# Fourteen gate tiles and the ssd up-projection as split-half products, with one of the adds moved to GpSimd

## The chip, the cores and the metric

One Trainium2 chip; the program runs on 8 cores (two dies of four), each with its own share of the tokens and no exchange between cores. The time of a run is the device time of the slowest core, in microseconds (us). The profile shows one execution on the slowest core. Two versions are told apart here from about 2% on.

## The reference, cut to what matters

One layer of a hybrid encoder, in float32, on two sequences of 256 and 1024 tokens, width 1024:

```
proj = rms_norm(x) @ w_in                       # q k v u v_g z xBC dt gates
y_a = window_attention(q, k, v, ...)            # width 512
y_b = spatial_gating(u, v_g, ...)               # width 512
y_c = ssd_branch(z, xBC, dt, ...)               # width 1024, ends in an rms norm per group of 512
gt = sigmoid(gates).reshape(b, s, 3, 1024)
merged = gt[0]*(y_a @ w_up_attn) + gt[1]*(y_b @ w_up_gmlp) + gt[2]*(y_c @ w_up_ssd)
h = x + merged @ w_out
out = h + square(relu(rms_norm(h) @ w_ff1)) @ w_ff2
```

## The kernel before, in words

Each core owns 172 tokens (OWN); activations lie with the features on the 128 partitions and the tokens along the row. All weights are cut into 146 tiles of 128 output features by 1024 inputs (512 KB), numbered 0 to 145 in the order of KINDS: B, x, gv, u, C, k, v, q (22 to 25), z (26 to 33), gate (34 to 57), ab (58 to 65: attention and gmlp up-projection in one tile), c (66 to 73: the ssd up-projection), out (74 to 81), ff1 (82 to 113), ff2 (114 to 145). A tile is 8 products, one for each block k of 128 inputs, summed in one bank of PSUM.

There are three ways to multiply a tile on TensorE (PE):

- whole (L369): raw f32 weights by raw f32 tokens, 172 columns. The profile shows two matmul records for each product. So are u, C, q, z, gate, ab, c and out multiplied.
- products (L373 to L375): three products of split halves, for the wide tiles at the start.
- crossed (L380 and L382): weights and tokens are both held as a high half (rounded to fp32r) and a low half (the rest). One matmul takes the high weights by both halves of the tokens (344 columns), a second the low weights by the high tokens (172 columns). The sum of bank columns 0 to 171 and 172 to 343 is the result. So are ff1 and ff2 multiplied.

A tile that is split (SPLIT) needs helpers. ScalarE (ACT) writes the high half of its weights (high_half, L797), VectorE (DVE) the low half (low_half, L1093), both for tile n+2 in their step n. There are 3 buffers of halves (NPART) and 6 of raw weights (NRAW). For a crossed tile ScalarE also copies the second half of the bank to SBUF (copy_cross, L805), and VectorE adds that to the first half (add_cross, L1305).

Each engine runs an order written out by hand, a loop over n. PE's step n multiplies tile n and then does small work of other branches. Step n of ScalarE and VectorE reads tile n-1 out of its bank first, then makes the halves for tile n+2, then does what is listed for that n: attention scores, softmax, exponentials of the ssd branch, norms. All engines work strictly in that order. Late tiles share three banks, so tile n waits (bank_free) until tile n-3 has been read out by VectorE. Raw weights are loaded by SP in tile order: tile n waits for the buffer of tile n-6, which is free when that tile's low half is written (split tiles) or its products are done (others).

Places that the change touches:

- ScalarE's steps 38 to 54 hold, in order: the copies of the attention's turned probabilities for the first half of the queries (copy_probs, L947, steps 39 to 42), the reading of the first attention result and the fourth round of ssd exponentials (step 43), the exponentials of the second half (44, 45), eight scalings of probabilities (46, L1012), copy_probs again (49 to 52), the large exponential of grown (51), Silu of z (52), Sigmoid of 16 gates (54).
- PE's steps 38 to 41 and 48 to 51 turn probabilities, 39 to 42 and 49 to 52 multiply them by the values (L563, which waits for copy_probs), 39 to 42 make the second scores (L537), and from 52 on y_products(n-52) follow each tile.
- VectorE copies a raw gate tile out of its bank (L1312). For a c tile it multiplies the bank by the gate into part (L1335) and adds part to merged (L1337). The ssd result y is scaled by its norm in steps 59 and 65 (L1473), four blocks each.
- The first two c tiles are multiplied side by side, k by k, each k waiting for its block of y.
- GpSimd (POOL) adds part to merged for the ab tiles (L1507), and works on y in steps 53 to 60.

Of the kernel before, what the change touches and what calls it, by code (L numbers as in the profile page):

```python
# [25 lines left out]
P = 128  # L26
# [44 lines left out]
SPLIT = {n: m for m, n in enumerate(n for n, (kind, _) in enumerate(TILES) if kind in ("B", "x", "gv", "k", "v", "ff1", "ff2"))}  # L71
SPLIT_TILES = list(SPLIT)
CROSSED = [n for n, (kind, i) in enumerate(TILES) if kind == "ff1" or kind == "ff2" and i % 4 == 3]
# [3 lines left out]
def build_program():  # L77
# [12 lines left out]
    with ExitStack() as ctx:  # L90
# [49 lines left out]
        with ExitStack() as s2:  # L140
            kT, vT = sb("kT", [P, HALO], F32, s2), sb("vT", [P, HALO], F32, s2)
            gv, q = sb("gv", [P, G, GVW], F32, s2), sb("q", [P, G, OWN], F32, s2)
            with ExitStack() as s3:
# [11 lines left out]
                with ExitStack() as s4:  # L155
                    bias = sb("bias", [P, HEADS, 344], F32, s4)
                    S = sb("scores", [P, HEADS, KEYS], F32, s4)
                    edge_rows, probs_T = sb("edge_sb", [HPAD, 2, KEYS], F32, s4), sb("probs_T", [KB, 2, 3 * HALF], F32, s4)
                    v_tok, stat = sb("v_tok", [KB, 2, 3, P], F32, s4), sb("stat", [HALF, 2, 5, HEADS], F32, s4)
                    other = sb("other", [HALF, 8, HALF], F32, s4)  # L160
                with ExitStack() as s4:
                    grown = sb("grown", [P, 2, KD, OWN], F32, s4)
                    y, y_cross = sb("y", [P, KD, OWN], F32, s4), sb("y_cross", [P, 2, 2, OWN], F32, s4)
                    y_root = sb("y_root", [P, SG, OWN], F32, s4)
            with ExitStack() as s3:
# [25 lines left out]
        (evacuated, conv_mid, conv_left, conv_done, conv_ready, own_kept, turned, b_taken, xw_ready, own_turned, state_full,  # L191
         state_read) = (sem(n) for n in (
             "evacuated", "conv_mid", "conv_left", "conv_done", "conv_ready", "own_kept", "turned", "b_taken", "xw_ready",
# [3 lines left out]
        (table_ok, bias_full, bias_copied, bias_out, bias_spread) = (sem(n) for n in (  # L197
            "table_ok", "bias_full", "bias_copied", "bias_out", "bias_spread"))
# [9 lines left out]
        (dt_floor, dt_log, bias_ready, seg_ready, seg_exp, seg_cb, pair_added, grown_in, grown_exp, y_full, y_crossed, y_step, y_skip, y_added, y_gated, y_sq, y_sq_added,  # L208
         y_summed, y_logged, y_rooted, y_normal, z_ready, gate_ready) = (sem("s_" + n) for n in (
             "dt_floor", "dt_log", "bias_ready", "seg_ready", "seg_exp", "seg_cb", "pair_added", "grown_in", "grown_exp", "y_full", "y_crossed", "y_step", "y_skip",  # L210
# [4 lines left out]
             "squared", "hid_high", "hid_low", "out_step", "out_ok"))  # L215
        out_stored = [sem(f"out_stored{s}") for s in range(2)]
# [80 lines left out]
        with nc.Block() as block:  # L297
            @block.sync
            def _(sp):
# [31 lines left out]
                for n in range(3, NTILES):  # L331
# [6 lines left out]
                    if n == FIRST["q"] + 4:  # L338

                        sp.wait_ge(unit_full, FIRST["q"] - NALL)  # L340
                        sp.wait_ge(bias_spread, 16)
# [22 lines left out]
                sp.wait_ge(bias_out, 16)  # L364

            @block.tensor
            def _(pe):
# [200 lines left out]
                def y_products(f):  # L568
# [6 lines left out]
                    else:  # L575
                        pe.wait_ge(y_step, f - 1)
# [102 lines left out]
                for n in range(NALL, FIRST["ab"]):  # L679
# [47 lines left out]
                def late_operand(kind, k):  # L727

                    pe.wait_ge({"c": y_normal, "out": c_added, "ff1": hg_low}[kind], k + 1)
# [59 lines left out]
            def _(act):  # L789
# [77 lines left out]
                def silu(n):  # L867
                    act.wait_ge(conv_done, n + 1)
# [23 lines left out]
                for n in range(3, NALL + 5):  # L892
# [14 lines left out]
                    if n == 7:  # L907
                        act.wait_ge(bias_out, 16)
                        act.dma_start(bias_rows_d, bias_row_d.rearrange("(o h) r -> o (h r)", o=1).to_broadcast([P, HEADS * 512])
                                      ).then_inc(bias_spread, 16)  # L910
# [39 lines left out]
                for n in range(NALL + 5, NTILES + 1):  # L950
# [79 lines left out]
                    if n in EXPONENTS:  # L1030
# [3 lines left out]
                        for i2, (d, _, to) in enumerate((whole_part(g, t), half_part(g, t))):  # L1034
# [4 lines left out]
                            last.then_inc(seg_exp, 1)  # L1039
                    if n == 52:  # L1040
# [11 lines left out]
                    if 54 <= n < 58 or 59 <= n < 63:  # L1052
# [8 lines left out]
                        act.activation(sq_ring[:, f % 2] if f % 4 else sq_total[:], y[:, f], ACT.Square).then_inc(y_sq, 1)  # L1061
                    if n in (58, 64):
# [16 lines left out]
            def _(dve):  # L1079
# [15 lines left out]
                def evacuate(n):  # L1095

                    to = raw[:, n % 2]
                    if n >= 2:
                        dve.wait_ge(conv_done, n - 1)
# [7 lines left out]
                def taps(n):  # L1107
                    c, src, to = channel(n), raw[:, n % 2], conv[:, n % 2, 0:TX]
                    dve.wait_ge(conv_mid, n + 1)
                    dve.scalar_tensor_tensor(to, src[:, 0:TX], conv_wb[:, 0, c:c + 1], to, ALU.mult, ALU.add).then_inc(conv_left, 1)  # L1110
                    dve.wait_ge(conv_left, n + 1)
                    dve.scalar_tensor_tensor(to, src[:, 2:TX + 2], conv_wb[:, 2, c:c + 1], to, ALU.mult, ALU.add).then_inc(conv_done, 1)
# [195 lines left out]
                for n in range(NALL + 5, NTILES + 1):  # L1308
                    kind, i = TILES[n - 1]
                    if kind in ("u", "q", "z", "gate"):  # L1310
# [18 lines left out]
                    elif kind == "c":  # L1329
                        dve.wait_ge(gate_ready, 2)  # L1330
                        tile_done(dve, n - 1)
# [22 lines left out]
                    elif kind == "ff2" and i % 4 == 3:  # L1354
# [8 lines left out]
                        dve.tensor_tensor(h[:, f], h[:, f], t, ALU.add).then_inc(out_ok, 1)  # L1363
                    if n + 2 < NTILES:
# [32 lines left out]
                    if n in (23, 24):  # L1397
# [4 lines left out]
                                          u[:, 2 * j:2 * j + 2], ALU.mult).then_inc(mix_read, 1)  # L1402
                    if n == 27:
# [45 lines left out]
                    if 53 <= n < 61:  # L1449
# [5 lines left out]
                        if f >= 2:  # L1455
                            dve.wait_ge(y_added, f - 1)
                        dve.tensor_tensor(y_cross[:, f % 2], ps[:, A[f % 2], 0:2 * OWN].rearrange("p (d t) -> p d t", d=2), grown[:, :, f],
                                          ALU.mult).then_inc(y_crossed, 1)
                        dve.wait_ge(y_crossed, f + 1)
                        dve.tensor_tensor(y[:, f], ps[:, M[f % 2], 0:OWN], y_cross[:, f % 2, 0], ALU.add).then_inc(y_step, 1)  # L1460
                        dve.wait_ge(y_step, f + 1)
                        dve.scalar_tensor_tensor(y[:, f], x_own[:, f], d_col[:, f:f + 1], y[:, f], ALU.mult, ALU.add).then_inc(y_skip, 1)
# [168 lines left out]
```

## Time and profile before

| what | us |
|---|---|
| three runs: median, lowest, highest | 543.53, 543.27, 620.71 |
| the profiled execution: its time | 543.02 |
| its span on the slowest core, core 5 (cores 539.2 to 541.5) | 541.5 |
| PE busy of the span | 527.2 (97%) |
| VectorE, ScalarE, GpSimd busy | 315.7, 248.7, 62.1 |

The span runs from the first to the last instruction of a core; the time holds 1.5 us around it. A busy PE is one with matmuls in flight, not one at its peak: what counts is how far apart equal matmuls start, and where PE stands idle. In a row of a timeline, the first number is the start, the second the length, the bracket the idle time of that engine just before and what ended it.

### The profile page before, as it was taken

The numbers are of one execution on the slowest core, as the hardware profiler recorded it, in microseconds if no ns is written. First come the engines' busy times: TensorE is split into PE (matmuls) and PEld (weight loads), VectorE is DVE, ScalarE is ACT, GpSimd is POOL, SyncE is SP. The second block draws the span as 40 slices with busy tenths as digits, with TensorE's granted clock in tenths as the row PEclk, the third lists the DMA queues.
The fourth block names the chain that finished last, engine by engine and source line by source line (L and its number), as shares of the span: only waits on it lengthen the run. The fifth ranks groups of instructions, "written<-read, shape, count | busy, mean of one in ns | idle before, by whom it ended". The sixth has DMA issues, their size and how long they took to land.

```text
span 541.5 us, 10649 instructions; the slowest of 8 cores (539.2 to 541.5 us)
## 1 busy us (share of the span) xinstructions
PE 527.2 (97%) x3670; PEld 503.4 (93%) x3670; DVE 315.7 (58%) x556; ACT 248.7 (46%) x440; POOL 62.1 (11%) x78
## 2 busy tenths in 40 slices
PE   6999998999999999999999999999999999999996
PEld 4879988999999999988979988999999999999996
DVE  3876676435644215668847124633369888766663
ACT  4965325322323136551917470410257777645541
POOL 0001000000000000000000012410144555400000
PEclk9999998999999999999999999999999999999999
DMA  8960112118004527787644953468778777777770
GB/s 200 291 236 1 40 45 76 41 40 134 22 2 132 181 77 226 169 255 229 223 140 152 237 209 120 153 205 278 236 246 273 248 244 240 248 253 236 248 216 15
DMA packets 28801, 92.32 MB, mean 170 GB/s; under 512 B 4259, under 2 KB 7651, under 8 KB 28364
## 3 DMA queue, kind: packets, MB, share of 16 engines
q1 hardware_dynamic: 27756, 87.22, 51.6%
q10 hardware_dynamic: 992, 4.41, 3.9%
q8 instruction: 31, 0.51, 0.4%
q14 instruction: 22, 0.18, 0.1%
HBM read 90.85 MB, written 2.86 MB: 173 GB/s over the span
## 4 chain that ended last, share of the span: by engine, by line
PE 89%; DVE 4%; DMA 2%; issue 2%; ACT 2%; SPq 1%; ACTq 0%; DVEq 0%
PE ps L369 29%; PE ps L380 18%; PE ps L382 7%; PE ps L373 7%; PE ps L374 7%; PE ps L375 7%; PE ps L436 4%; DMA stage<-in_x_T 2%; PE ps L563 1%; PE ps L537 1%; PE ps L583 1%; PE ps L420 1%; PE ps L578 1%; PE ps L549 1%; PE ps L605 1%
## 5 line engine op out<-in xcount | busy, mean ns | idle before, releaser
L1093 DVE TENSOR_TENSOR w_lo<-w_raw,w_hi 128x1024 fp32r<-128x1024 f32 x78 | 95.4, 1223 | 31.2 <-ACT w_hi L797 31.0
L797 ACT ACTIVATE w_hi<-w_raw 128x1024 fp32r<-128x1024 f32 x78 | 82.1, 1054 | 51.3 <-PE ps L375 27.1
L369 PE MATMUL ps<-xo,w_raw 128*128 128x172 f32 (+1 forms) x672 | 104.0, 311 | 0.0
L369 PEld LDWEIGHTS ps<-xo,w_raw 128*128 128x128 f32 x672 | 98.8, 189 | 5.5 <-issue 5.3
L380 PE MATMUL ps<-hg,w_hi 128*128 128x344 f32 x256 | 69.7, 355 | 0.2 <-DVE ff_t L1305 0.2
L380 PE MATMUL ps<-hidden,w_hi 128*128 128x344 f32 x256 | 69.2, 353 | 0.0
L382 PE MATMUL ps<-hg,w_lo 128*128 128x172 f32 x256 | 61.9, 242 | 0.0
L382 PE MATMUL ps<-hidden,w_lo 128*128 128x172 f32 x256 | 61.9, 242 | 0.0
L373 PE MATMUL ps<-xh,w_hi 128*128 128x428 f32 (+1 forms) x128 | 46.4, 363 | 5.2 <-DVE xr L1156 2.7
L373 PE MATMUL ps<-xr,w_hi 128*128 128x300 f32 x160 | 48.5, 303 | 1.3 <-DVE xr L1156 1.3
L382 PEld LDWEIGHTS ps<-hg,w_lo 128*128 128x128 f32 x256 | 49.0, 191 | 0.0
L382 PEld LDWEIGHTS ps<-hidden,w_lo 128*128 128x128 f32 x256 | 48.9, 191 | 0.0
L380 PEld LDWEIGHTS ps<-hg,w_hi 128*128 128x128 f32 x256 | 48.1, 188 | 0.6 <-issue 0.4
L375 PE MATMUL ps<-xr,w_hi 128*128 128x300 f32 x160 | 48.2, 301 | 0.0
L380 PEld LDWEIGHTS ps<-hidden,w_hi 128*128 128x128 f32 x256 | 48.1, 188 | 0.0
L374 PE MATMUL ps<-xr,w_lo 128*128 128x300 f32 x160 | 48.1, 301 | 0.0
L374 PE MATMUL ps<-xh,w_lo 128*128 128x428 f32 (+1 forms) x128 | 45.1, 353 | 0.0
L375 PE MATMUL ps<-xh,w_hi 128*128 128x428 f32 (+1 forms) x128 | 45.0, 351 | 0.0
L1516 POOL TENSOR_TENSOR hidden<-ff_t,hidden 128x172 fp32r<-128x172 f32 x32 | 35.6, 1112 | 34.5 <-ACT hidden L1076 34.5
L373 PEld LDWEIGHTS ps<-xr,w_hi 128*128 128x128 f32 x160 | 30.2, 188 | 1.9 <-issue 1.7
L373 PEld LDWEIGHTS ps<-xh,w_hi 128*128 128x128 f32 x128 | 24.5, 192 | 7.3 <-issue 6.7
L374 PEld LDWEIGHTS ps<-xr,w_lo 128*128 128x128 f32 x160 | 30.1, 188 | 0.1
(252 smaller groups left out, 816.4 us busy)
## 6 DMA issues: line engine op xcount, KB each, us to landing
w_raw<-in_w_tiles SPq DMA_DIRECT2D x144, 512.0 KB, 4.7
decay<-s_ac_rows ACTq DMA_DIRECT2D x4, 516.0 KB, 7.0
s_bias_rows<-s_bias_row ACTq DMA_DIRECT2D x1, 2048.0 KB, 16.1
stage<-in_x_T SPq DMA_DIRECT2D x3, 514.0 KB, 10.5
xin_more<-in_x_T SPq DMA_DIRECT2D x3, 514.0 KB, 13.7
grown<-s_ac_pairs SPq DMA_DIRECT2D x2, 688.0 KB, 12.0
w_mix_sb<-in_w_mix SPq DMA_DIRECT2D x1, 1032.0 KB, 10.3
bias<-s_bias_rows SPq DMA_DIRECT2D x1, 1026.0 KB, 8.4
```

Of the source, the lines that this page charges most:

```text
L369: return pe.matmul(out, w_raw[:, n % NRAW, k], x, start=first, stop=last)
L373: pe.matmul(out, w_hi[:, s, k], x_hi, start=first, stop=False)
L374: pe.matmul(out, w_lo[:, s, k], x_hi, start=False, stop=False)
L375: return pe.matmul(out, w_hi[:, s, k], x_lo, start=False, stop=last)
L380: pe.matmul(bank[:, 0:2 * OWN].rearrange("p (i t) -> p i t", i=2), w_hi[:, s, k], x_both, start=first, stop=False, skip_group_check=True)
L382: return pe.matmul(bank[:, 0:OWN], w_lo[:, s, k], x_both[:, 0], start=False, stop=last, skip_group_check=True)
L420: mm = pe.transpose(ps[:, M[t // 4], P * (t % 4):P * (t % 4 + 1)], src[:, start:start + P], IDENT)
L436: mm = pe.matmul(ps[:, M[2], P * d:P * (d + 1)], b_tok[:, j // 4, d, t], xw[:, j % 2, t], start=t == tiles[0], stop=t == tiles[-1])
L537: pe.matmul(ps[0:HALF, A[e % 2], 0:KEYS], q[rows, pair, HALF * i:HALF * i + HALF], kT[rows, HALF * i:HALF * i + KEYS], start=True, stop=Tr ...
L797: act.activation(w_hi[:, m % NPART], w_raw[:, n % NRAW], ACT.Identity).then_inc(w_high, 1)
L1093: dve.tensor_tensor(w_lo[:, s], w_raw[:, n % NRAW], w_hi[:, s].bitcast(F32), ALU.subtract).then_inc(w_low, 1)
L1516: pool.tensor_tensor(hidden[:, 1, i], ff_t[:, i % 2], hidden[:, 0, i].bitcast(F32), ALU.subtract).then_inc(hid_low, 1)
```

## The change

Tiles 40 to 44 and 49 to 57 (PAIRED: gates 6 to 10 and 15 to 23) and the eight c tiles are multiplied as crossed instead of whole. Gate tiles 45 to 48 stay raw, and so do the first six. This brings with it:

- 22 more high halves of weights on ScalarE and 22 low halves on VectorE, 22 copy_cross on ScalarE; VectorE's copy of a gate becomes add_cross, which waits for ScalarE.
- The tokens' halves: xo_pair (128 x 1376), high on ScalarE in step 24, low on VectorE in step 26; y_pair, eight blocks of 172, high on ScalarE in steps 60 and 65, low on VectorE in steps 62 and 65. The second scaling of y moves from VectorE's step 65 to its step 64.
- For a c tile VectorE does add_cross and the multiplication by the gate; the add to merged goes to GpSimd. The first out tiles wait for that add, the c tiles for the low halves of y.
- Raw buffers of the 22 tiles become free at their low half, not at the end of their products.
- Some semaphores are merged into others with adjusted counts (conv_left and conv_done into conv_step, y_crossed, y_step and y_skip into y_step, bias_spread into bias_out); their waits stay the same.

```diff
+PAIRED = [*range(40, 45), *range(49, 58)]
-SPLIT = {... if kind in ("B", "x", "gv", "k", "v", "ff1", "ff2"))}
+SPLIT = {... if kind in ("B", "x", "gv", "k", "v", "c", "ff1", "ff2") or n in PAIRED)}
-CROSSED = [n ... if kind == "ff1" or kind == "ff2" and i % 4 == 3]
+CROSSED = [n ... if n in PAIRED or kind in ("c", "ff1") or kind == "ff2" and i % 4 == 3]
# PE
+                    if n in PAIRED:
+                        pe.wait_ge(operand_low, 1)
...
+                        elif n in PAIRED:
+                            mm = crossed(bank, n, k, xo_pair[:, :, k], first, last)
...
+                    if kind == "c":
+                        pe.wait_ge(operand_low, 1 + k + 1)
...
-                    if kind == "ff1":
-                        return crossed(bank, n, k, hg[:, :, k], k == 0, k == KD - 1)
+                    if n in CROSSED:
+                        return crossed(bank, n, k, {"c": y_pair, "ff1": hg}[kind][:, :, k], k == 0, k == KD - 1)
# ScalarE
+                    if n == 24:
+                        act.wait_ge(rows_out, 48)
+                        act.activation(xo_pair[:, 0], xo[:, :, 1:OWN + 1], ACT.Identity).then_inc(operand_high, 1)
+                    if n in (60, 65):
+                        for f in (range(4) if n == 60 else range(4, KD)):
+                            act.wait_ge(y_normal, f + 1)
+                            act.activation(y_pair[:, 0, f], y[:, f], ACT.Identity).then_inc(operand_high, 1)
# VectorE
-                    if kind in ("u", "q", "z", "gate"):
+                    if n - 1 in PAIRED:
+                        add_cross(n - 1, gates[:, i], unit_read)
+                    elif kind in ("u", "q", "z", "gate"):
...
-                        tile_done(dve, n - 1)
                         dve.wait_ge(ab_added, KD)
...
-                        dve.tensor_tensor(part[:, i % 2], bank_of(n - 1)[:, 0:OWN], gates[:, 2 * KD + i], ALU.mult).then_inc(unit_read, 1)
+                        add_cross(n - 1, part[:, i % 2], unit_read)
                         read_out(dve, n - 1)
-                        dve.tensor_tensor(merged[:, i], merged[:, i], part[:, i % 2], ALU.add).then_inc(c_added, 1)
+                        dve.tensor_tensor(part[:, i % 2], part[:, i % 2], gates[:, 2 * KD + i], ALU.mult).then_inc(c_gated, 1)
...
+                    if n in (62, 65):
+                        for f in (range(4) if n == 62 else range(4, KD)):
+                            dve.wait_ge(operand_high, f + 2)
+                            dve.tensor_tensor(y_pair[:, 1, f], y[:, f], y_pair[:, 0, f].bitcast(F32), ALU.subtract).then_inc(operand_low, 1)
...
+                    if n == 26:
+                        dve.wait_ge(operand_high, 1)
+                        dve.tensor_tensor(xo_pair[:, 1], xo[:, :, 1:OWN + 1], xo_pair[:, 0].bitcast(F32), ALU.subtract).then_inc(operand_low, 1)
...
-                    if n in (59, 65):
-                        g = n // 65
+                    if n in (59, 64):
+                        g = n // 64
# GpSimd
+                    if kind == "c":
+                        pool.wait_ge(ab_added, KD)
+                        pool.wait_ge(c_gated, i + 1)
+                        pool.tensor_tensor(merged[:, i], merged[:, i], part[:, i % 2], ALU.add).then_inc(c_added, 1)
```

## Rows read from the trace of the kernel before

**Rows 1.** The page's first part: busy time, share of the span, instructions.

```profile
PE 527.2 (97%) x3670; PEld 503.4 (93%) x3670; DVE 315.7 (58%) x556; ACT 248.7 (46%) x440; POOL 62.1 (11%) x78
```

**Rows 2.** Whom PE waited for: us in total, times, longest.

```profile
PE ps L373 <- DVE stage L1102: 2.5, 2, 2.2
...
PE ps L380 <- DVE ff_t L1305: 0.2, 1, 0.2
```

**Rows 3.** PE's timeline: values, six gate tiles, turning, the c and out tiles.

```profile
272.37 0.87 PE L563 MATMUL ps<-probs_T,v_tok 114*64 114x86 f32 x12
...
287.91 14.31 PE L369 MATMUL ps<-xo,w_raw 128*128 128x172 f32 x96
302.05 0.61 PE L549 MATMUL ps<-masks_sb,scores 86*114 86x86 f32 x6
302.50 2.54 PE L369 MATMUL ps<-xo,w_raw 128*128 128x172 f32 x16
...
360.30 18.83 PE L369 MATMUL ps<-y,w_raw 128*128 128x172 f32 x128
378.96 18.83 PE L369 MATMUL ps<-merged,w_raw 128*128 128x172 f32 x128
```

**Rows 4.** Stretches of ff1 and ff2: PE, PEld, DVE, ACT, POOL busy, clock, DMA.

```profile
404.00:467.00 63.00, 62.81 (x463) 62.44 (x462) 55.77 (x92) 46.66 (x88) 33.03 (x30) 1.00 0.78 254
467.00:535.00 68.00, 68.00 (x506) 68.00 (x505) 45.34 (x55) 34.32 (x41) 2.33 (x2) 1.00 0.68 215
```

**Rows 5.** Groups of the page: busy, mean ns of one, idle before.

```profile
L1093 DVE TENSOR_TENSOR w_lo<-w_raw,w_hi 128x1024 fp32r<-128x1024 f32 x78 | 95.4, 1223 | 31.2 <-ACT w_hi L797 31.0
L797 ACT ACTIVATE w_hi<-w_raw 128x1024 fp32r<-128x1024 f32 x78 | 82.1, 1054 | 51.3 <-PE ps L375 27.1
```

**Rows 6.** The tile cross: duration min, median, max in ns.

```profile
L805 ACT ACTIVATE cross<-ps x40: 296/316/317, 401.9 to 537.2; 128x172 f32<-128x172 f32 x40
```

**Rows 7.** ScalarE's timeline, steps 25, 39, 43 and 46.

```profile
230.75 0.87 ACT L989 ACTIVATE v_tok<-ps 114x384 f32<-114x384 f32 x2 [3.23 <-PE ps L516]
...
270.44 0.64 ACT L947 ACTIVATE probs_T<-ps 114x258 f32<-114x258 f32 x2
...
287.33 0.46 ACT L1017 ACTIVATE yab<-ps 128x344 f32<-128x344 f32 x1 [3.58 <-PE ps L563]
...
297.74 3.87 ACT L1012 ACTIVATE scores<-scores,stat 86x342 f32<-86x342 f32 x8 [0.66 <-DVE stat L1301]
```

**Rows 8.** VectorE's timeline, the scores of step 40.

```profile
274.74 0.93 DVE L1420 TENSOR_TENSOR scores<-ps,bias 86x342 f32<-86x342 f32 x2 [1.85 <-PE ps L537]
...
276.45 0.86 DVE L1284 TENSOR_REDUCE stat<-scores 86x2 f32<-86x684 f32 x1
```

**Rows 9.** VectorE's timeline, its work on y in steps 54 and 55.

```profile
322.64 0.52 DVE L1457 TENSOR_TENSOR y_cross<-ps,grown 128x344 f32<-128x344 f32 x1 [1.01 <-PE ps L583]
...
326.58 0.52 DVE L1457 TENSOR_TENSOR y_cross<-ps,grown 128x344 f32<-128x344 f32 x1 [1.08 <-PE ps L583]
...
327.95 0.33 DVE L1468 TENSOR_TENSOR sq_total<-sq_total,sq_ring 128x172 f32<-128x172 f32 x1
```

**Rows 10.** VectorE's timeline, the second scaling of y and the first c tile.

```profile
358.56 1.60 DVE L1473 SCALAR_TENSOR_TENSOR y<-y,ssd_g_sb,y_root 128x172 f32<-128x172 f32 x4
...
365.01 0.34 DVE L1335 TENSOR_TENSOR part<-ps,gates 128x172 f32<-128x172 f32 x1 [4.04 <-PE ps L369]
```

**Rows 11.** The timeline of all engines near 394.6 us, two rows.

```profile
394.59 1.22 DVE L1093 TENSOR_TENSOR w_lo<-w_raw,w_hi 128x1024 fp32r<-128x1024 f32 x1
394.61 1.60 POOL L1512 TENSOR_TENSOR sq_total<-sq_total,sq_ring 128x172 f32<-128x172 f32 x1 [1.78 <-ACT sq_ring L1073]
```

**Rows 12.** A stretch after PE's longest wait; columns as in Rows 4.

```profile
92.00:95.00 3.00, 3.00 (x10) 2.80 (x9) 3.00 (x4) 1.25 (x1) 0.00 (x0) 0.50 0.00 0
```

**Rows 13.** Spans and mean granted clock of two of the eight cores.

```profile
core 5: 541.5 us, clock 0.995
core 7: 540.3 us, clock 1.000
```

More of the change, by code:

```diff
@@ L69 @@
 NALL = FIRST["gv"]
-SPLIT = {n: m for m, n in enumerate(n for n, (kind, _) in enumerate(TILES) if kind in ("B", "x", "gv", "k", "v", "ff1", "ff2"))}
+PAIRED = [*range(40, 45), *range(49, 58)]
+SPLIT = {n: m for m, n in enumerate(n for n, (kind, _) in enumerate(TILES) if kind in ("B", "x", "gv", "k", "v", "c", "ff1", "ff2") or n in PAIRED)}
 SPLIT_TILES = list(SPLIT)
-CROSSED = [n for n, (kind, i) in enumerate(TILES) if kind == "ff1" or kind == "ff2" and i % 4 == 3]
+CROSSED = [n for n, (kind, i) in enumerate(TILES) if n in PAIRED or kind in ("c", "ff1") or kind == "ff2" and i % 4 == 3]
 NRAW, NPART, NX = 6, 3, 8
@@ L160, in build_program @@
                     other = sb("other", [HALF, 8, HALF], F32, s4)
+                    xo_pair = sb("xo_pair", [P, 2, KD, OWN], F32R, s4)
                 with ExitStack() as s4:
@@ L196, in build_program @@
             "dt_added", "dt_chain", "dt_step", "dt_act", "sums_full", "rows_full", "sums_exp", "rows_read", "rows_out", "w_step", "w_ready"))
-        (table_ok, bias_full, bias_copied, bias_out, bias_spread) = (sem(n) for n in (
-            "table_ok", "bias_full", "bias_copied", "bias_out", "bias_spread"))
+        (table_ok, bias_full, bias_copied, bias_out) = (sem(n) for n in (
+            "table_ok", "bias_full", "bias_copied", "bias_out"))
         (unit_full, unit_read, b_copied, part_full) = (sem(n) for n in ("unit_full", "unit_read", "cross_copied", "part_full"))
@@ L363, in _ @@
                 sp.wait_ge(rows_out, 48)
-                sp.wait_ge(bias_out, 16)
+                sp.wait_ge(bias_out, 32)
             @block.tensor
@@ L727, in late_operand @@
                 def late_operand(kind, k):
-                    pe.wait_ge({"c": y_normal, "out": c_added, "ff1": hg_low}[kind], k + 1)
+                    if kind == "c":
+                        pe.wait_ge(operand_low, 1 + k + 1)
+                    elif kind == "out":
+                        pe.wait_ge(c_added, k + 1)
+                    else:
+                        pe.wait_ge(hg_low, k + 1)
                 def late_product(n, k):
                     kind, bank = TILES[n][0], bank_of(n)
-                    if kind == "ff1":
-                        return crossed(bank, n, k, hg[:, :, k], k == 0, k == KD - 1)
+                    if n in CROSSED:
+                        return crossed(bank, n, k, {"c": y_pair, "ff1": hg}[kind][:, :, k], k == 0, k == KD - 1)
                     return whole(bank[:, 0:OWN], n, k, (y if kind == "c" else merged)[:, k], k == 0, k == KD - 1)
@@ L1109, in taps @@
                     dve.wait_ge(conv_mid, n + 1)
-                    dve.scalar_tensor_tensor(to, src[:, 0:TX], conv_wb[:, 0, c:c + 1], to, ALU.mult, ALU.add).then_inc(conv_left, 1)
-                    dve.wait_ge(conv_left, n + 1)
-                    dve.scalar_tensor_tensor(to, src[:, 2:TX + 2], conv_wb[:, 2, c:c + 1], to, ALU.mult, ALU.add).then_inc(conv_done, 1)
+                    dve.scalar_tensor_tensor(to, src[:, 0:TX], conv_wb[:, 0, c:c + 1], to, ALU.mult, ALU.add).then_inc(conv_step, 1)
+                    dve.wait_ge(conv_step, 2 * n + 1)
+                    dve.scalar_tensor_tensor(to, src[:, 2:TX + 2], conv_wb[:, 2, c:c + 1], to, ALU.mult, ALU.add).then_inc(conv_step, 1)
                 def take_b(g):
@@ L1457, in _ @@
                         dve.tensor_tensor(y_cross[:, f % 2], ps[:, A[f % 2], 0:2 * OWN].rearrange("p (d t) -> p d t", d=2), grown[:, :, f],
-                                          ALU.mult).then_inc(y_crossed, 1)
-                        dve.wait_ge(y_crossed, f + 1)
+                                          ALU.mult).then_inc(y_step, 1)
+                        dve.wait_ge(y_step, 3 * f + 1)
                         dve.tensor_tensor(y[:, f], ps[:, M[f % 2], 0:OWN], y_cross[:, f % 2, 0], ALU.add).then_inc(y_step, 1)
-                        dve.wait_ge(y_step, f + 1)
-                        dve.scalar_tensor_tensor(y[:, f], x_own[:, f], d_col[:, f:f + 1], y[:, f], ALU.mult, ALU.add).then_inc(y_skip, 1)
+                        dve.wait_ge(y_step, 3 * f + 2)
+                        dve.scalar_tensor_tensor(y[:, f], x_own[:, f], d_col[:, f:f + 1], y[:, f], ALU.mult, ALU.add).then_inc(y_step, 1)
                     if 55 <= n < 58 or 60 <= n < 63:
```

23 lines of the change are left out of this document (13 added, 10 removed).

## The prediction

> **What bounds the kernel now.** I read the page's busy shares first: PE 97%, VectorE 58%, ScalarE 46% [rows 1]. The reader is to see that PE is the bound on average and the helpers have room on average, which says nothing yet of a single stage. Next, whom PE waited for: its longest wait, 2.2 us, is on VectorE in the first third; in the whole stretch of gates, ab, c and out there is no wait at all, and one of 0.2 us in ff1 [rows 2]. So in the changed stretch the time is PE's own pace, a faster tile is worth its full difference, and every wait that the change brings in costs its full length. Third, the timelines of ScalarE and VectorE beside PE's there, for who can keep up once each tile needs them.
>
> **What PE gains.** Six raw gate tiles start at 287.91 and the next work at 302.05: 14.14/6 = 2.357 us each. Eight raw c tiles take 378.96 - 360.30 = 18.66: 2.333 each [rows 3]. A crossed tile is 16 matmuls; ff1 shows 463 in 62.81 us busy, 2.170 a tile, ff2 506 in 68.00, 2.150 [rows 4]; I take 2.165. Gates: 14 x 0.192 = 2.7 us; c: 8 x 0.168 = 1.3. Together -4.0 (from 22 x (2.333 - 2.170) = -3.6 to 22 x (2.357 - 2.150) = -4.6).
>
> **What the helpers must add, on average.** ScalarE: 22 x (1.054 + 0.316) = 30 us of high halves and bank copies; VectorE: 22 x 1.223 = 27 us of low halves [rows 5, 6]. Spread over gates and c that fits. It isn't spread: ScalarE's order is fixed, a high half stands at its step's start behind all of the step before, and VectorE in turn stands in its low half until the high one is there. I follow the order step by step.
>
> **Tokens' halves of the gates.** 1376 columns, by width 1.42 us on ScalarE and 1.64 on VectorE [rows 5]. ScalarE in step 25 was idle for 3.23 us [rows 7], so its part is covered; VectorE's lies before a wait for the norms of q and k. I take 0 (0 to 1.6 where that cover is gone).
>
> **Tiles 40 to 44.** In step 39 ScalarE began copy_probs at 270.44 without idling [rows 7], being late from eight scalings. Now the high halves of 40 and 41 stand before it: 2 x 1.054 us later, about 272.65, finished at 273.3. PE wanted it at 272.37 [rows 3], and can start on its first half: a wait of about 0.7. VectorE, which waits in the low half of 40 to 271.6, then has per step the scores and their maximum (274.74 to 277.31 = 2.57 [rows 8]), 1.22 and a sum of 0.34: 4.2 to 4.3 with gaps, against 4.5 for PE's step (2.17 and 2.3 of attention). It keeps up, late. Some of the gain on 40 to 42 is eaten: 0.6 in all (0 to 1.1).
>
> **Tile 49.** This is the main cost. From 287.33 ScalarE is in one chain: reading the first attention result, 16 exponentials, eight more, then from 297.74 eight scalings to 301.61, idle in between only 0.66 for VectorE's reciprocal [rows 7]. High_half(49) is the first thing of step 47, right behind. With the bank copies of 43 and 44 (0.3 each) in the chain the scalings end at about 302.1; high half to 303.2, low half to 304.5. PE has done tiles 43 to 48 (two crossed, four raw, about 0.3 us earlier than before) and one turning, and is ready at about 302.15 where it began at 302.50 [rows 3]. Wait: 2.4 us (2.0 to 2.8; the chain's length is fixed, so little is open). Behind VectorE's standing low half are the read-outs of tiles 47 and 48; PE needs those only for tiles 50 and 51, after it.
>
> **What the wait does to PE's clock.** After the 2.2 us wait of [rows 2] the granted clock was 0.50, the lower level of 1.2 GHz, for the whole stretch of 92 to 95 us [rows 12], some 3.3 us in all. That loses about 1.6 us. It doesn't strike every core: core 5 has a mean clock of 0.995, core 7 of 1.000, and it is 1.2 us shorter [rows 13]. The new wait is longer than that one, and the slowest of eight cores sets the time, so I add 1.5 (0 to 1.7).
>
> **Tiles 50 to 57.** VectorE from y_cross to the last add of a step: 326.58 to 328.28 = 1.70, every 3.94 us [rows 9]. With add_cross and low half it needs 3.3 to 3.5, against PE's 3.86 - 0.19 = 3.67. ScalarE's lumps (exponential of grown, Silu, Sigmoid) hold the bank copies up by 1 to 2 us, but a bank is wanted two tiles later. Cover is 1 us at the tightest; I take 0 (0 to 1.5).
>
> **The c tiles.** The four scalings of y, 1.60 us, ended just before c began [rows 10]; a step earlier, they leave room for the low halves (four times some 0.3). Cost 0 (0 to 0.4). Tiles 66 and 67 end together, and ScalarE stands in copy_cross(66) until then, with high_half(69) behind it. So 69's halves take 0.1 + 0.32 + 1.05 + 1.22 = 2.7 us from there, and PE does only tile 68 in that time, 2.17: wait 0.5. Later steps of VectorE cost 0.34 + 0.44 + 1.22 = 2.0, under 2.17. The add moved to GpSimd took 1.60 us where it lay beside a low half, which itself stayed at 1.22 [rows 11]; even so it fits in 2.17. At the end, copy, sum, product and GpSimd's add make 1.5 to 2.7 us, and out needs the last block only after 14 raw products, 4.1 us: 0.
>
> By the Trainium skill (SBUF - State Buffer, "SBUF: two separate sides") a VectorE instruction with two SBUF inputs and a GpSimd instruction that reads SBUF exclude each other, and the one that starts first keeps the other out for its whole length. This speaks against moving the add beside the low halves; the row agrees as far as GpSimd came second there. Were it always GpSimd that is first, the sum would grow as in the third rival below.
>
> **The sum.** -4.0 + 0.6 + 2.4 + 0.5 + 1.5 = +1.0 us. Against the profiled execution, 543.02 (span 541.5 and 1.5 around it), that is 544.0; the median of the runs is 0.51 above that execution, so 544.5. Loads start earlier, as raw buffers are freed at the low half; PE waits for none now, so I count nothing.
>
> **The rivals.**
> 1. The clock doesn't fall on the slowest core: 544.5 - 1.5 = 543.0. For: core 7 [rows 13]. Against: each of eight cores can fall, and the slowest counts.
> 2. The weights of 49 are in time, and the gain remains: 543.5 - 4.0 + 0.6 + 0.5 = 540.6. It needs ScalarE's chain to run some 2.4 us faster than its rows; for it, only that attention starts a little earlier; against, the fixed order.
> 3. Slower: VectorE becomes the bound in c. If GpSimd's add starts first and the low half has to wait out its own part (1.60 - 1.22, about 0.4 [rows 11]), VectorE's step is 2.0 + 0.4 = 2.4 against 2.165; it decides from 2.165 on. Tile 69 waits 0.4 longer, and four more tiles some 0.25 each: +1.4, so 545.9. Against: the low half follows the product on VectorE at once wherever its high half is ready, so it is mostly first.
> That the split pace isn't reached (xo_pair's columns are contiguous, as hg's) would cost at most the 4.0 and is in the remainder.
>
> **How the numbers follow.** Forecast 0.50, rival 1 0.18, rival 2 0.13, rival 3 0.12, anything else 0.07. The range takes in all of them with the bounds of the pace and of the waits: 540.2 to 546.6. About 2% (10.9 us) is what a measurement of this kernel tells from no change; the gain is capped at 4.6 us, so faster by that 0.01; slower by that would need three times the waits that I find, 0.03; within, 0.96.
>
> **What the changed profile would show.** PE's waits list gains a wait on w_lo of 2 to 3 us at tile 49, after the eight scalings; one of about 0.7 on probs_T near 272; one of about 0.5 at tile 69. After the first, a stretch at a granted clock of 0.50. Gate and c tiles show 344-column and 172-column pairs every 0.27 us. VectorE's idle time before low_half(49) is about 5 us, ended by ScalarE. The prediction is wrong if tile 49 starts without a wait, if the y steps grow beyond 3.9 us (ScalarE's lumps reach PE through the banks), or if PE waits at each c tile.

## The result: 0.7% slower, above the range

The changed kernel took 547.72 us (median of five runs, 546.95 to 549.07). Its time is 1.0072 of that of the kernel before, with a 95% interval of 1.0057 to 1.0086: some 3.9 us slower, where 1.0 was forecast. (In some executions of any kernel a die runs at a lower clock and some per cent longer; these are left out of every ratio here.) The direction and "within 2%" held; the size did not, and 547.7 lies above the range (540.2 to 546.6). The profiled execution took 547.72, with a span of 546.2 on core 0.

First the spans of the cores after the change [rows 13]. The eight lie between 540.0 and 546.2 us, where those before lay between 539.2 and 541.5: what the change costs differs from core to core.

```profile
core 0: 546.2 us, clock 0.994
...
core 5: 540.0 us, clock 0.997
```

The page's first part after the change [rows 1], and of its groups those that were to grow [rows 5]:

```profile
PE 525.9 (96%) x3670; PEld 501.4 (92%) x3670; DVE 344.2 (63%) x587; ACT 278.8 (51%) x493; POOL 73.7 (13%) x86
...
L1115 DVE TENSOR_TENSOR w_lo<-w_raw,w_hi 128x1024 fp32r<-128x1024 f32 x100 | 122.6, 1226 | 45.4 <-ACT w_hi L812 45.2
L812 ACT ACTIVATE w_hi<-w_raw 128x1024 fp32r<-128x1024 f32 x100 | 104.9, 1053 | 59.4 <-PE ps L381 27.1
```

ScalarE grew by 30.1 us and VectorE by 28.5, as worked out (30 and 27). What the sum of the helpers' work doesn't tell is where PE waits. The views here are of core 0, the slowest. Its waits (us in total, times, longest), to be read against [rows 2]:

```profile
PE ps L386 <- DVE part L1327: 2.9, 2, 1.9
PE ps L379 <- DVE stage L1124: 2.6, 2, 2.4
PE ps L386 <- DVE gates L1336: 2.4, 1, 2.4
...
PE ps L386 <- DVE ff_t L1327: 0.6, 2, 0.3
PE ps L569 <- ACT probs_T L962: 0.4, 1, 0.4
```

The line of stage was there before. The lines of gates, of part and of probs_T are new, and that of ff_t has become a longer one. (A wait is put down to the read-out that freed the bank, the instruction just ahead of the low half on VectorE; the next views show that the low half itself was late.) PE's timeline has them in place, answering to [rows 3]: the start, the length, and in the bracket the wait before it.

```profile
273.30 0.90 PE L569 MATMUL ps<-probs_T,v_tok 114*64 114x86 f32 x12 [0.41 <-ACT probs_T L962]
...
302.08 0.61 PE L555 MATMUL ps<-masks_sb,scores 86*114 86x86 f32 x6
305.05 0.40 PE L386 MATMUL ps<-xo_pair,w_hi 128*128 128x344 f32 x1 [2.36 <-DVE gates L1336]
...
369.17 0.40 PE L386 MATMUL ps<-y_pair,w_hi 128*128 128x344 f32 x1 [0.96 <-DVE part L1327]
...
375.60 0.55 PE L386 MATMUL ps<-y_pair,w_hi 128*128 128x344 f32 x1 [1.92 <-DVE part L1327]
```

The waits of 2.36 (tile 49) and 0.41 (values) were forecast at 2.4 and 0.7. The one of 0.96 (tile 69) was forecast at 0.5. The one of 1.92 us at 375.60 (tile 71) was not forecast at all. ScalarE's timeline tells the two large ones apart [rows 7]:

```profile
302.32 2.94 ACT L812 ACTIVATE w_hi<-w_raw 128x1024 fp32r<-128x1024 f32 x3
...
372.96 1.06 ACT L812 ACTIVATE w_hi<-w_raw 128x1024 fp32r<-128x1024 f32 x1 [4.28 <-DMA w_raw<-in_w_tiles]
```

At 302.32 it came straight from the eight scalings, without idling: late by its order. At 372.96, the high half of tile 71, it had stood for 4.28 us, and what ended that was a weight load. SP's queue shows what had been put ahead of it, x_res (688 KB, for the out tiles), among the weights of the c tiles:

```profile
359.64 0.64 SPq L363 DMA_DIRECT2D x_res<-in_x_T  x1
361.86 17.53 SPq L313 DMA_DIRECT2D w_raw<-in_w_tiles  x9
```

VectorE and, in a fence of its own, GpSimd. The first row answers to the idle 5 us that were forecast before low_half(49); the second to the steps of [rows 9], where a lump of ScalarE kept one read-out back by 1.66 us and PE waited for nothing; the rest to [rows 10, 11]:

```profile
303.46 1.23 DVE L1115 TENSOR_TENSOR w_lo<-w_raw,w_hi 128x1024 fp32r<-128x1024 f32 x1 [4.78 <-ACT w_hi L812]
...
328.44 0.34 DVE L1327 TENSOR_TENSOR gates<-ps,cross 128x172 f32<-128x172 f32 x1 [1.66 <-ACT cross L820]
...
358.38 1.61 DVE L1503 SCALAR_TENSOR_TENSOR y<-y,ssd_g_sb,y_root 128x172 f32<-128x172 f32 x4
359.91 0.32 DVE L1348 TENSOR_TENSOR merged<-ps,gates 128x172 f32<-128x172 f32 x1
...
367.30 1.61 DVE L1115 TENSOR_TENSOR w_lo<-w_raw,w_hi 128x1024 fp32r<-128x1024 f32 x1 [0.17 <-ACT w_hi L812]
369.52 1.22 DVE L1115 TENSOR_TENSOR w_lo<-w_raw,w_hi 128x1024 fp32r<-128x1024 f32 x1
```

```profile
367.28 0.56 POOL L1541 TENSOR_TENSOR merged<-merged,part 128x172 f32<-128x172 f32 x1 [2.64 <-DVE part L1360]
369.75 1.41 POOL L1541 TENSOR_TENSOR merged<-merged,part 128x172 f32<-128x172 f32 x1 [1.92 <-DVE part L1360]
```

Last, two stretches in the order of [rows 4] (busy of PE, PEld, VectorE, ScalarE, GpSimd, the clock, the DMA share, GB/s), about the wait at tile 71 [rows 12]:

```profile
372.00:376.00 4.00, 2.08 (x15) 1.91 (x15) 1.78 (x4) 2.65 (x5) 0.12 (x1) 0.96 0.86 292
376.00:380.00 4.00, 4.00 (x21) 4.00 (x20) 2.88 (x5) 1.24 (x2) 2.80 (x2) 0.61 0.76 246
```

The granted clock fell after that wait, to a mean of 0.61 over four microseconds: part of them at the lower level of 1.2 GHz. After the wait at tile 49 it stayed at full on this core.

From the starts of PE's first matmuls of each stage, core 5 before against core 0 after (us):

| stage | before | forecast | after | all eight cores after |
|---|---|---|---|---|
| turning of step 38 to the turning of step 48 | 32.60 | -0.36 | -0.42 | -0.42 |
| to the first ab tile | 36.2 | +2.2 | +0.8 | +0.8 on four, +2.3 on four |
| ab | 22.0 | 0 | +0.4 | +0.35 to +0.4 |
| c | 18.7 | -0.85 | +3.5 | -0.2 to +3.8 |
| out | 18.55 | 0 | 0.0 | 0.0 |
| ff1 | 70.3 | 0 | +0.4 | +0.4 |

(The turning of step 48 is the one just ahead of tile 49. Forecast, from the prediction's terms: five tiles x 0.192 less 0.6; nine x 0.192 against 2.4 and 1.5; eight x 0.168 against 0.5.) On the four cores where the clock fell after tile 49 only one stage is far off, and it is the one that was to gain: c. On core 0 the stage up to ab is also 1.4 under the forecast, as the clock fell in c instead.

### The profile page after: what moved, and what is told of

Same layout as the page of the kernel before. It is cut to its first block, busy times and chain, and to the rows that moved or that the text cites. A ratio compares the mean times of both kernels' runs of the same rounds, so it can differ in the third digit from the quotient of the medians.

```text
span 546.2 us, 10899 instructions; the slowest of 8 cores (540.0 to 546.2 us)
## 1 busy us (share of the span) xinstructions
PE 525.9 (96%) x3670; PEld 501.4 (92%) x3670; DVE 344.2 (63%) x587; ACT 278.8 (51%) x493; POOL 73.7 (13%) x86
## 4 chain that ended last, share of the span: by engine, by line
PE 80%; DVE 6%; ACT 4%; DMA 4%; issue 3%; SPq 1%; ACTq 0%; DVEq 0%; POOL 0%; POOLq 0%
PE ps L386 22%; PE ps L375 16%; PE ps L388 9%; PE ps L379 7%; PE ps L380 7%; PE ps L381 7%; PE ps L442 4%; DMA w_raw<-in_w_tiles 2%; DMA stage<-in_x_T 2%; PE ps L569 1%; ACT w_hi L812 1%; PE ps L543 1%; PE ps L589 1%; PE ps L426 1%; PE ps L584 1%
## 5 line engine op out<-in xcount | busy, mean ns | idle before, releaser
L1115 DVE TENSOR_TENSOR w_lo<-w_raw,w_hi 128x1024 fp32r<-128x1024 f32 x100 | 122.6, 1226 | 45.4 <-ACT w_hi L812 45.2
L812 ACT ACTIVATE w_hi<-w_raw 128x1024 fp32r<-128x1024 f32 x100 | 104.9, 1053 | 59.4 <-PE ps L381 27.1
L375 PE MATMUL ps<-xo,w_raw 128*128 128x172 f32 (+1 forms) x448 | 68.2, 310 | 0.0
L375 PEld LDWEIGHTS ps<-xo,w_raw 128*128 128x128 f32 x448 | 65.9, 189 | 2.3 <-issue 2.0
L820 ACT ACTIVATE cross<-ps 128x172 f32<-128x172 f32 x62 | 19.3, 311 | 54.8 <-PE ps L388 54.8
L386 PE MATMUL ps<-xo_pair,w_hi 128*128 128x344 f32 x112 | 32.1, 360 | 2.4 <-DVE gates L1336 2.4
```

The source lines that it names most:

```text
L375: return pe.matmul(out, w_raw[:, n % NRAW, k], x, start=first, stop=last)
L386: pe.matmul(bank[:, 0:2 * OWN].rearrange("p (i t) -> p i t", i=2), w_hi[:, s, k], x_both, start=first, stop=False, skip_group_check=True)
L812: act.activation(w_hi[:, m % NPART], w_raw[:, n % NRAW], ACT.Identity).then_inc(w_high, 1)
L820: act.activation(cross[:, m % 2], bank_of(n)[:, OWN:2 * OWN], ACT.Identity).then_inc(b_copied, 1)
L1115: dve.tensor_tensor(w_lo[:, s], w_raw[:, n % NRAW], w_hi[:, s].bitcast(F32), ALU.subtract).then_inc(w_low, 1)
```

## The experiments

**x_res earlier.** If the late weights of 71 are x_res's doing, x_res four tiles earlier removes that wait.

```diff
-                    if n == FIRST["c"] + 4:
+                    if n == FIRST["c"]:
```

> The load of x_res (688 KB) is issued ahead of the weights of tile 67 instead of ahead of those of tile 71; nothing else changes. Theory, late loads: the waits of 0.55 to 2.9 us at tile 71 come from x_res, which shares the DMA engines with the weights of 70 and 71 just when these are wanted two tiles ahead of their products. Then ScalarE's wait for w_raw in step 69 (4.3 us on the slowest core) goes, PE has no wait at tile 71, the c tiles take 18.2 to 18.6 us on every core, and the time falls by 2 to 3 us against the changed kernel (ratio to before 1.002 to 1.004). Rival, the burst: the loads of 72 to 75, which now follow 71 at once since split tiles free their buffers early, slow 71's load: the wait at 71 stays, at 0.5 us or more on several cores, and the time with it. Rival, the helpers: VectorE's step is too long in c; then waits stay at each tile and the time is unchanged within 0.5 us.

Measured: ratio 1.0074 [1.0056, 1.0092], no better. The wait at tile 71 is gone on all cores, but six of them have another. Core 0's waits in c:

```profile
PE ps L386 <- DVE part L1327: 1.0, 1, 1.0
PE ps L386 <- DVE merged L1348: 0.9, 1, 0.9
```

The second is at the start of c, 0.4 to 1.1 us: now the weights of tile 67 came late. And c still took up to 21.8 us, on core 7, where waits of 0.62 and 1.11 us came close together and the clock fell after them. So x_res does delay what stands behind it, but moving it ahead only moved the wait to other tiles, which are also wanted early.

**The high half of 49 ahead of the eight scalings.** This removes what made the order late at tile 49.

```diff
-                    if n + 2 < NTILES:
+                    if n + 2 < NTILES and n + 2 != 49:
                         high_half(n + 2)
+                    if n == 46:
+                        high_half(49)
```

> ScalarE's high half of tile 49 stands at the start of step 46, ahead of the eight scalings, instead of behind them in step 47. Theory: the wait of 2.4 us at tile 49 is the order of ScalarE alone; it falls to under 0.3 us, the clock has no reason to fall after it, and the stretch from the turning at 302 us to the first ab tile is 34.6 us on all cores (before the change 36.2; with it 37.0 or 38.5). Time down by 2.4 to 3.9 us on the cores, ratio to before 1.000 to 1.004, as c stays as it is. Rival, the wait only moves: the scalings end 1.05 us later, and PE waits 0.5 us or more for the turned probabilities, so that under 1.5 us is won.

Measured: 1.0093 [1.0058, 1.0128], no gain. The wait at 49 is gone on all cores, so its cause was the order, as predicted. But PE then waited for the values' probabilities, 0.5 to 2.4 us. ScalarE, PE and SP's queue of core 5:

```profile
302.88 0.32 ACT L820 ACTIVATE cross<-ps 128x172 f32<-128x172 f32 x1
307.45 1.06 ACT L812 ACTIVATE w_hi<-w_raw 128x1024 fp32r<-128x1024 f32 x1 [4.25 <-DMA w_raw<-in_w_tiles]
```

```profile
308.93 0.91 PE L569 MATMUL ps<-probs_T,v_tok 114*64 114x86 f32 x12 [2.44 <-ACT probs_T L962]
```

```profile
293.66 1.15 SPq L357 DMA_DIRECT2D grown<-s_ac_pairs  x2
```

It is the same pattern at another place: the high half of tile 52 stands at the head of ScalarE's step 50 and waits for weights, with copy_probs behind it. In SP's order grown (1376 KB in two loads) stands ahead of them, behind the weights of tile 51. In the changed kernel PE came 2.4 us later for the wait at 49, which gave these weights the time.

**The c tiles alone, and the gates alone.**

```diff
 # c alone
-PAIRED = [*range(40, 45), *range(49, 58)]
+PAIRED = []
```

> Only the eight c tiles are split; all gate tiles are raw (the tokens' halves xo_pair are still made, unused). Theory: the c part by itself costs: c tiles with a wait of 1.0 at tile 69 and 0 to 3 us at tile 71 for late loads, 0.3 us in ab, 0.3 in ff1; together +1 to +4 us by core, ratio 1.003 to 1.007. Rival: the gates part is the main cost (a wait of 2.4 and the clock); then c alone is within 1 us of before, ratio 0.998 to 1.002.

```diff
 # gates alone
-... if kind in ("B", "x", "gv", "k", "v", "c", "ff1", "ff2") or n in PAIRED)}
+... if kind in ("B", "x", "gv", "k", "v", "ff1", "ff2") or n in PAIRED)}
-CROSSED = [n ... if n in PAIRED or kind in ("c", "ff1") or ...]
+CROSSED = [n ... if n in PAIRED or kind == "ff1" or ...]
 # and y_pair left out, the scaling of y and the add to merged as before
```

> Only the fourteen gate tiles are split; the c tiles are raw as before, VectorE adds to merged. Theory: from 268 to 302 us -0.4, from there to ab +0.75, or +2.25 on cores where the clock falls after the wait at tile 49; the slowest core +0.3 to +1.9 us, ratio 1.000 to 1.004. Rival: the gates part makes nearly all of the loss, ratio 1.005 to 1.007.

Measured: c alone 1.0053 [1.0033, 1.0073], the gates alone 1.0030 [1.0014, 1.0045]. Each half is slower by itself. That c, with fewer tiles, costs more than the gates isn't shown, as the intervals overlap. The largest new wait of each, on core 6 of c alone and core 0 of the gates alone:

```profile
PE ps L386 <- DVE part L1327: 3.8, 2, 2.9
```

```profile
PE ps L386 <- DVE gates L1332: 2.4, 1, 2.4
```

With c alone, c itself took 18.4 us on five cores and 23.1 on core 6, where 2.9 us of wait at tile 71 and a fall of the clock came together; from the first ab tile to the first c tile it took 22.35 (22.0 before). With the gates alone the stage from the turning ahead of tile 49 to ab took 37.0 on six cores and 38.5 on two, those where the clock fell.

**x_res later.** Issued in step 74, behind the weights of tile 74 (not of 73, as the expectation says) and so of all c tiles, it can delay none of them.

```diff
-                    if n == FIRST["c"] + 4:
+                    if n == FIRST["c"] + 8:
```

> The changed kernel with the load of x_res moved behind the weights of tile 73 (it stood behind those of 70; ahead of 67 in the run before, where the wait at 71 went on all cores and a new one of 0.4 to 1.1 us came at tile 67). Theory, late loads: whichever weights stand next behind the 688 KB come late; behind 73 stand the first out tiles, which are raw and not wanted early. Then no wait at tile 67 or 71, only the 1.0 us at tile 69, c tiles in 18.2 to 18.5 us on all cores whose clock doesn't fall; time down 1.5 to 3 us against the changed kernel, ratio to before 1.002 to 1.005. Rival: the transfers are saturated from 360 us on whatever the order; then waits of 0.5 us and more at 70 to 73 remain on several cores, c at 19 us or more.

Measured: 545.17 and 545.91 us, two runs only and too few for a ratio. The profile is clear: c took 18.4 to 18.5 us on all eight cores. Core 0's waits:

```profile
PE ps L386 <- DVE gates L1336: 2.4, 1, 2.4
...
PE ps L386 <- DVE part L1327: 1.0, 1, 1.0
```

Tile 71 no longer waits on any core, and the scatter of c is gone: both hung on the place of x_res.

**49's high half early, and grown earlier.** grown's loads go ahead of the weights of their step (tile 51) instead of behind them; the order of ScalarE is as in the second experiment.

```diff
-                    load_w(n)
                     if n == FIRST["gate"] + 17:
                         ...  # the loads of grown
+                    load_w(n)
```

> The high half of 49 ahead of the scalings as in the run before, and the two loads of grown (1376 KB) issued ahead of the weights of tile 51 instead of behind them. Theory: the waits for turned probabilities of 0.5 to 2.4 us that came in when the wait at 49 was taken away are the weights of 52, late behind grown, for which ScalarE stands in step 50 ahead of its copy. Grown can start some 3 us earlier, while little else is moved. Then these waits fall to under 0.4 us and the stretch from the turning at 302 us to the first ab tile is 34.6 us, down from 36.2 before the change; the clock doesn't fall there. Ratio to before 0.998 to 1.003, c being as in the changed kernel. Rival: the lateness is in the weights of 51 to 53 as such, then waits of 0.5 us or more move to another tile.

Measured: 1.0019 [1.0001, 1.0038]. grown's loads now start while SP's queue would stand waiting for the buffer of tile 51, on core 5 at 288.29 instead of 293.66:

```profile
288.29 1.59 SPq L356 DMA_DIRECT2D grown<-s_ac_pairs  x2
```

From the turning ahead of tile 49 to ab: 34.6 to 34.7 us on all eight cores, 1.6 under the kernel before: nine tiles x 0.192 are 1.73, so here the pace is nearly all kept. What is left is c; core 6, waits and ScalarE:

```profile
PE ps L386 <- DVE part L1329: 4.6, 2, 3.6
```

```profile
371.68 1.06 ACT L812 ACTIVATE w_hi<-w_raw 128x1024 fp32r<-128x1024 f32 x1 [5.98 <-DMA w_raw<-in_w_tiles]
```

**All of it: 49 and grown early, x_res later, copy_probs ahead of the high half of 41.** To the edits above comes:

```diff
-                    if n + 2 < NTILES and n + 2 != 49:
+                    if n + 2 < NTILES and n + 2 not in (41, 49):
# behind the call of copy_probs
+                        if i2 == 0 and n == 39:
+                            high_half(41)
```

> All moves together: high half of 49 ahead of the scalings, grown ahead of the weights of 51, x_res behind those of 73, and in step 39 the copy of turned probabilities ahead of the high half of 41. By stages against before: to 302 us -0.8, gates -1.6, ab +0.35, c -0.3, ff1 +0.3: -2.0 us, ratio 0.994 to 0.998, and faster than the changed kernel by 5 to 6 us. Rival: the clock falls elsewhere or loads are late at another place, then a ratio of 0.999 to 1.003.

Measured: 0.9979 [0.9959, 0.9998], faster than before by about 1.1 us. All cores took 34.6 us to ab, 22.4 in ab, 18.5 in c; up to the turning it stayed at -0.42, where -0.8 was expected. Its wait in c on core 0, and the low halves (least, median, longest in ns):

```profile
PE ps L386 <- DVE part L1331: 1.0, 1, 1.0
```

```profile
L1119 DVE TENSOR_TENSOR w_lo<-w_raw,w_hi x100: 1209/1225/1612, 34.2 to 528.8; 128x1024 fp32r<-128x1024 f32 x100
```

**The same, with the add back on VectorE.**

```diff
                         dve.tensor_tensor(part[:, i % 2], part[:, i % 2], gates[:, 2 * KD + i], ALU.mult).then_inc(c_gated, 1)
+                        dve.wait_ge(c_gated, i + 1)
+                        dve.tensor_tensor(merged[:, i], merged[:, i], part[:, i % 2], ALU.add).then_inc(c_added, 1)
# GpSimd
-                    if kind == "c":
-                        ...
```

> As the kernel with all moves, but VectorE adds to merged itself, as before the change; GpSimd does nothing in c. If GpSimd's add in front of the low half of 69 is what stretched that from 1.22 to 1.61 us, the low half is 1.22 again, but VectorE's step grows by the add, 0.44: the wait at 69 stays at about 1.0, and VectorE's step of 2.45 exceeds 2.17, so that tiles 70 to 73 wait 0.2 to 0.3 each: 0.5 to 1 us slower than with GpSimd's add. If the add on GpSimd costs more than it saves, this kernel is faster.

Measured: 0.9974 [0.9959, 0.9988], the same within the intervals.

```profile
PE ps L386 <- DVE part L1331: 0.8, 1, 0.8
```

```profile
L1119 DVE TENSOR_TENSOR w_lo<-w_raw,w_hi x100: 1211/1225/1229, 35.0 to 531.2; 128x1024 fp32r<-128x1024 f32 x100
```

No low half was stretched any more, and the wait at 69 fell by 0.2 only; c was 0.25 longer (18.7), ff1 0.25 shorter (70.4). The waits that were expected at tiles 70 to 73 did not come. Moving the add to GpSimd neither cost nor gained what can be measured.

**The gates with all their mends, c raw as before.**

```diff
-SPLIT = {... "k", "v", "c", "ff1", "ff2") or n in PAIRED)}
+SPLIT = {... "k", "v", "ff1", "ff2") or n in PAIRED)}
# high_half(49), grown's loads and copy_probs as above; y, merged and x_res as before the change
```

> The fourteen gate tiles split, with all that mended their waits (the high half of 49 ahead of the eight scalings, grown behind the weights of tile 51, copy_probs ahead of the high half of 41), and the c tiles raw as in the kernel before, with x_res where it was. My theory is that the waits, not the pace, decided, and that the split c tiles as they stand are worth nothing: in the kernel with all of it mended c gains 0.2 with its wait at tile 69, and ab and ff1 each lose 0.3 to 0.4 before and after it. Then this kernel keeps the gates' -0.4 and -1.6, ab, c and ff1 stay as before, and it is 2.0 us faster than before (ratio 0.996, 0.994 to 0.998), at or under the kernel with c split. The rival, that the split c tiles are worth their pace of 1.3 us once they don't wait, puts it 1.0 us or more above that kernel, at some 1.0 us faster than before or less (0.998 or more). PE waits nowhere in the gates over 0.2 us, no stretch after 300 us has a clock under 0.95, and from ab to c it takes 22.0.

(grown's loads stand ahead of the weights of tile 51 here too, not behind them as the expectation says.)

Measured: 541.96 us, 0.9959 [0.9942, 0.9977]: 2.2 us faster than before, the lowest ratio of all, with one tile kind of the change left out. Stage times are what was expected on every core: 32.2 to the turning, 34.6 to ab, 22.0 in ab. c took 18.7 and ff1 70.3. No four microseconds between 264 and 530 had a mean clock under 0.97 on any core, and PE's waits in this stretch on core 4, its slowest, were:

```profile
PE ps L386 <- DVE ff_t L1327: 0.2, 1, 0.2
PE ps L543 <- DVE scores L1447: 0.2, 1, 0.2
```

(The first is as in [rows 2], the second is new.) The intervals of this kernel and of the one with c split as well overlap, so that it is better than that one isn't shown. That c split is not worth its pace of 1.3 us is: 1.3 us are 0.0024, and the kernel with c split is 0.0020 behind instead of 0.0024 ahead. By stages it lost 0.4 in ab and 0.3 in ff1 and gained 0.2 in c.

## Why the prediction was wrong, point by point

**What bounds the kernel.** Held. PE had no slack in this stretch: every new wait showed up in the time of its stage.

**The pace.** Held. A high and a low matmul follow each other every 0.27 us, 2.165 a tile. Nine gate tiles gave 1.6 of 1.73 us once their waits were mended. In c, eight tiles with a wait of 1.0 took 18.5, so 17.5 without it, 1.2 under 18.7.

**Tokens' halves, tiles 40 to 44.** Held: a wait of 0.41 on the probabilities where 0.7 was forecast (0.1 of the difference is a sum: 270.44 and 2 x 1.054 are 272.55, not 272.65), and -0.42 over the whole first part against -0.36. Where the 0.5 us went that this leaves of the five tiles' 0.96 is not all told by that wait: with copy_probs ahead of the high half it was gone, 0.2 for the scores had come, and -0.42 stayed.

**Tile 49.** Held in size (2.36 against 2.4), place and cause: VectorE idle 4.78 us behind ScalarE, straight after the scalings, and gone once the high half was moved ahead of them.

**The clock after it.** Right in size, wrong in place. The fall after the 2.4 us wait cost 1.5 us, but in the four kernels that have this wait it came on only 12 of 32 cores' profiles, four of eight in the changed kernel, and core 0 was not among them. On core 0 it fell after tile 71 instead. So one fall on the slowest core was the right sum, by another way than the one given: that was luck.

**The step that failed.** "Loads start earlier, as raw buffers are freed at the low half; PE waits for none now, so I count nothing." PE waits for none of the loads before, but a raw tile's weights are wanted when PE comes to it, a split tile's when ScalarE makes the high half, two tiles earlier: some 4.3 to 4.7 us. SP's order has two lumps in this stretch, grown (1376 KB) and x_res (688 KB), and what stands behind them was late by this measure. The trace before already has it for tile 71, in SP's queue and in the time from issue to landing (the last number, us):

```profile
358.62 0.63 SPq L357 DMA_DIRECT2D x_res<-in_x_T  x1
360.54 0.34 SPq L307 DMA_DIRECT2D w_raw<-in_w_tiles  x1
```

```profile
w_raw<-in_w_tiles SPq DMA_DIRECT2D x1, 512.0 KB, 7.7
```

On that core, core 5, these weights landed at 368.2, and PE came to tile 71 at 371.96 (360.30 and five tiles of 2.333): they lay ready for 3.7 us, less than the 4.3 to 4.7 by which they are wanted earlier. After the change they also took longer to land, 11.0 us on core 0 and from 5.9 to 12.0 on the eight cores, against 6.7 to 9.3 before. On core 0 both were needed: ScalarE was ready for them at 368.68, so at 7.7 us they would have been 0.9 late, and PE's wait was 2.4 shorter than ScalarE's. Why they took longer stays open; the loads of tiles 72 to 74 now follow within 4 us of them, as their buffers are freed early, but no run takes that away alone.

Behind x_res the tile 71 waited 0.55 to 2.92 us on five of eight cores (1.92 on core 0; the fall of the clock to 0.61 over four microseconds adds 0.39 x 4 = 1.6, together 3.5 of the 3.7 us by which c was longer there than with x_res later). Behind grown it was tile 52, unseen until the wait at 49 was gone. Moving x_res later and grown earlier removed both. In the four kernels with c split and x_res behind tile 70's weights, tile 71 waited on 15 of 32 cores' profiles; in the four with x_res elsewhere, on none of 32. The question to ask of [rows 2] was not whether PE waits for loads, but how long each load lies ready before its first reader, and who that reader is now.

**Tile 69.** Right in mechanism, 0.96 instead of 0.5. The sum of that term took 1.22 for the low half; it was 1.61, as GpSimd's add had started 0.02 us ahead of it. That is the rival of GpSimd first, at one tile instead of five, where 0.4 was its price too. From then on, where a low half ran beside it, GpSimd came second and its add was stretched, 1.41 against 0.56, as in [rows 11] (which show another add of the same shape, not the moved one). The Trainium skill (SBUF — State Buffer, "SBUF: two separate sides") has whichever starts first keep the other out for its whole length. The traces agree as to who pays, with 0.39 us on a low half that came 0.02 behind an add of 0.56, and every low half at 1.23 or less once the add was gone from GpSimd. As to the price they differ: by the rule it would be some 0.54 (an estimate, 0.56 less 0.02), and the measured 0.39 decides. The wait fell by 0.2 only, though, not by 0.4, as VectorE's own add then stood ahead of that low half: it began 0.70 us behind the start of the product instead of 0.50.

**ab and ff1, counted at nothing.** ab lost 0.35 to 0.4, at the upper bound given for the moved scaling. In step 64 VectorE now has a low half and the four scalings in one chain (357.25 to 359.91), and the read-out of tile 64 comes behind it. That this is the cause is argued, not shown: PE's list has no wait in ab. One product of the last ab tile starts 0.2 us late at 360.4, right behind that read-out, which would be half of the loss. The kernels with c split had 22.3 to 22.4 there, and those with c raw 22.0. ff1 lost 0.4: two waits on ff_t, 0.6 in all, where there was one of 0.2. With the add back on VectorE there was one of 0.3 to 0.5, and ff1 took 70.4. The moved add alone isn't it: with the c tiles alone it was on GpSimd too, there was one wait of 0.2, and ff1 took 70.4. What delays ff1 stays open.

**The rivals.** That the clock doesn't fall on the slowest core was refuted on core 0, though after tile 71, and that 49 is in time by its wait of 2.36. With the order mended 49 was in time, but the gain of its stage came only once grown was moved too. The third had its mechanism at one tile only: VectorE did not become the bound of c, which took 18.4 to 18.5 us once x_res was out of the way.

## What to carry to other kernels

Splitting an operand moves the need for its weights to the helper that makes the halves, here two tiles ahead, and so every load's slack shrinks by that; look up the load queue for large transfers just ahead of such tiles and place them where raw tiles follow, as x_res here, or early enough to have landed, as grown. A new wait can hide another behind it, so removing one at a time may show no gain at all until the last is gone (1.0093, 1.0019, then 0.9979). And try a change's parts by themselves in their mended form: here the gates alone were worth 2.2 us, and the c tiles, whose pace gain is 1.3, next to nothing.

## What the runs showed of the hardware

Two things stand out. The same idle time of PE, 2.35 to 2.43 us at the same instruction, was followed by a fall of the granted clock on 12 of 32 cores' profiles and not on 20, so its cost was 0 or 1.5 us, and no run shows what decides; in each of these four kernels two to four of the eight cores paid. And a load of 512 KB that stands behind one of 688 KB was late by very unequal amounts on the eight cores of one execution: 0.55 to 2.92 us of wait at tile 71 on five of them and none on three, and up to 3.6 in another kernel. An average DMA share of 0.76 to 0.86 doesn't tell this; the idle time of ScalarE before that high half (4.28 us on core 0, 5.98 on the worst) does.
